# All four weight sums of the seven-product FFN units, from GpSimd to VectorE

## The chip, the cores and the metric

One core of a Trainium2 chip runs the whole program. The metric is the time of one execution on the device, in microseconds: the median of several runs. PE is TensorE, DVE is VectorE, ACT is ScalarE, POOL is GpSimd and SP is the engine that issues most loads.

## What is computed

Two layers of a decoder for 512 prompt tokens and 8 single-token sequences, 520 rows in all, in float32. Layer 0 has a gated linear recurrence with a pooling mixer, layer 1 a retention mixer. Each layer ends in a dense SwiGLU block, and only that block is touched here:

```python
def swiglu(h, w_gate, w_up, w_down):
    return (jax.nn.silu(h @ w_gate) * (h @ w_up)) @ w_down
...
        x = x + y
        x = x + swiglu(rms_norm(x, norm_ffn[i]), w_ffn_gate[i], w_ffn_up[i], w_ffn_down[i])
```

The model width is 1024, the hidden width 2816, that is 22 tiles of 128.

## The kernel before

**Precision.** Every weight and every activation is split into a high part (`fwhi`, `g_hi`, `hc_hi`) and a rest (`fwlo`, `g_lo`, `hc_lo`). ACT writes the high part by a copy that rounds, DVE the rest by a subtraction, and PE multiplies high by high, high by rest and rest by high.

**Units.** The SwiGLU block of a layer runs as 34 steps (`STEPS`). A "g" step makes the gate and up products of one hidden tile, a "d" step two output tiles from a part of the hidden tiles; the parts have 6, 8 and 8 tiles. The first three "g" steps are plain. The other 31 are units that get a 2 x 2 block product from seven products instead of eight: the weight blocks `a11`, `a12`, `a21`, `a22` (128 x 512 each; 128 x 384 in part 0) and four sums of them: S1 = a22 + a21, S2 = S1 + a11, S3 = a11 + a21, S4 = S2 + a12. PE's order is a11, S2, S1, S3, a12, a22, S4, each product 12 matmuls (9 in part 0); the first "d" unit of part 2 (`LATE`) has another order.

**Groups.** The seven weight operands are split in four groups: A (a11 and S2), B (S1), C (a22 and S3), D (a12 and S4). A, C and D are 1024 elements a partition, B is 512. For each group ACT writes `fwhi` (line 602) when PE has finished the same group of the unit before and the sums are there, and DVE then writes `fwlo` (line 1195). PE waits for `fwlo`.

**Order on DVE.** It is written out by hand in `ffn`, from line 1337 on. In the turn of unit s: `hidden` (`hb`, line 1262) where the step before is a "g" step; `fwlo` A of unit s+1; `added` (`vw`, line 1270), which adds two of PE's results to copies that ACT made; `fwlo` B; for a "g" step before, the rests of the hidden sums (`g_lo`, lines 1202 and 1207); for a "d" step, an addition into `x` (line 1282); `fwlo` C; `outputs` (`yb`, line 1276); for a "d" step two more additions into `x` (lines 1289 and 1291); `fwlo` D. PE's product a22 waits for `vw`. The same turn on ACT: a copy, `fwhi` A, a second copy, `fwhi` B, the high parts of hidden sums, a silu, `fwhi` C, `fwhi` D, a silu.

**Order on POOL.** Also by hand: sums S3 and S4 of unit s+1, the block sums of the hidden tiles (`tb`, from `hb`; one instruction after an even tile, three after an odd one), `last_output` (line 1756, after `vw`), sums S1 and S2 of unit s+2. A sum is one addition of 128 x 512 in line 1703. So POOL works one to two units ahead of `fwhi`.

**Loads.** SP loads a chunk of four raw blocks (1 MB) into one of two places as soon as the last `fwlo` of the chunk two before it is written.

Of the kernel before, what the change touches and what calls it, by code (L numbers as in the profile page):

```python
# [99 lines left out]
RAW_AT = {"a21": 0, "a11": 1, "a12": 2, "a22": 3}  # L100
SUM_AT = {"S1": 4, "S2": 5, "S3": 6, "S4": 7}
# [5 lines left out]
def source_of(s, name):  # L107
    return SUM_AT[name] if name in SUM_AT else RAW_AT[name] + 8 * (s % 2)

# [43 lines left out]
def build(nc, io):  # L153
# [13 lines left out]
    raw = [at(f"raw{i}", [P, W_FULL], F32, offset=WB + 16384 * i) for i in range(2)]  # L167
    whi = [at(f"whi{i}", [P, W_FULL], F32R, offset=WB + o) for i, o in enumerate((32768, 24576))]
    wlo = [at(f"wlo{i}", [P, W_FULL], F32R, offset=WB + o) for i, o in enumerate((40960, 8192))]
# [115 lines left out]
    with ExitStack() as ctx:  # L285
# [104 lines left out]
        def _(sp):  # L390
# [13 lines left out]
            def ffn(l):  # L404
                for s, step in enumerate(STEPS):
                    if s < 2:
                        sp.wait_ge(s_wlo, (C_OI, C_END)[l] + s - 1)
                    else:
                        sp.wait_ge(f_wlo, chunk_done(l, s - 2))
                    dst = wsum[:, 8 * (s % 2):8 * (s % 2) + 4, :]  # L410
# [57 lines left out]
        def _(act):  # L468
# [491 lines left out]
        def _(dve):  # L960
# [249 lines left out]
            def ffn(l):  # L1210
# [119 lines left out]
                take_plain(2, 0)  # L1330
                ffn_lo(l, 3, "A")
# [5 lines left out]
                for s in range(N_PLAIN, N_S):  # L1337
# [305 lines left out]
        def _(pool):  # L1643
# [44 lines left out]
            def ffn(l):  # L1688
                def weight_sums(s, names):
                    n = P * pairs_of(s)  # L1690
                    u = 4 * unit_of(l, s)
                    for name in names:
                        i = SUM_AT[name] - 3
                        if name == "S1":
                            pool.wait_ge(s_raw[s % 2], 8 * (((C_OI, C_END + N_S)[l] + s) - s % 2) + 16)
                            if s == N_PLAIN:
                                pool.wait_ge(s_mm, (M_OI, M_END)[l])
                        if s > N_PLAIN:
                            pool.wait_ge(f_wlo, weights_done(l, s - 1, {"S1": "B", "S2": "A", "S3": "C", "S4": "D"}[name]))
                        if name in ("S2", "S4"):  # L1700
                            pool.wait_ge(f_ws, u + (1 if name == "S2" else 2))
                        one, other = {"S1": ("a22", "a21"), "S2": ("S1", "a11"), "S3": ("a11", "a21"), "S4": ("S2", "a12")}[name]
                        pool.tensor_tensor(wsum[:, SUM_AT[name], 0:n], wsum[:, source_of(s, one), 0:n],  # L1703
                                           wsum[:, source_of(s, other), 0:n], ALU.add).then_inc(f_ws, 1)

# [68 lines left out]
                weight_sums(N_PLAIN, ("S1", "S2"))  # L1774
# [3 lines left out]
                weight_sums(N_PLAIN, ("S3", "S4"))  # L1778
                weight_sums(N_PLAIN + 1, ("S1", "S2"))
                for s in range(N_PLAIN, N_S):  # L1780
                    step = STEPS[s]
                    if s == LATE:
                        hid_after(STEPS[s - 1][1])
                    if s + 1 < N_S:
                        weight_sums(s + 1, ("S3", "S4"))
                    if STEPS[s - 1][0] == "g" and s != LATE:
                        hid_after(STEPS[s - 1][1])
                    last_output(s)
                    if s + 2 < N_S:
                        weight_sums(s + 2, ("S1", "S2"))  # L1790
# [91 lines left out]
        def _(pe):  # L1882
# [257 lines left out]
            def ffn(l):  # L2140
                n1 = 1 + 2 * l

                def plain(s, up):
# [307 lines left out]
def gate_up(gate, up):  # L2451

    g, u = (m.reshape(KT, P, FT, P) for m in (gate, up))
    return np.stack([u[0::2], g[0::2], g[1::2], u[1::2]]).transpose(3, 2, 0, 1, 4).reshape(FT, P, 4, 512)


def down_chunks(w, part):
# [3 lines left out]
    r = np.stack([d[0::2, :, :, 1], d[0::2, :, :, 0], d[1::2, :, :, 0], d[1::2, :, :, 1]])  # L2461
    return r.transpose(3, 2, 0, 1, 4).reshape(KT // 2, P, 4, (b - a) // 2 * P)
# [72 lines left out]
```

## Time and profile before

| | us |
|---|---|
| median of three runs | 1570.74 (1570.32 to 1570.91) |
| the profiled execution's own time | 1571.69 |
| its span, first to last instruction | 1570.2 |
| PE busy | 1438.6 (92%) |
| DVE busy | 1153.8 (73%) |
| ACT busy | 665.4 (42%) |
| POOL busy | 795.7 (51%) |
| granted TensorE clock, mean | 0.966 |

The profile is one execution recorded instruction by instruction. Busy time is the time in which an engine had an instruction running; matmuls are pipelined, so a busy PE is not a PE at its peak. A row of the timeline gives the start, the duration, the engine, the line, what is written from what, and in brackets how long the engine had been idle and which instruction ended that. A row with x2 or x3 covers that many instructions that follow each other directly. The units of layer 0 lie between about 259 and 627 us, those of layer 1 between about 1187 and 1550 us.

### The profile page before, as it was taken

How to read it: one execution, taken by the hardware profiler on the slowest of the kernel's cores; microseconds unless marked ns; L12 is line 12 of the kernel's file. 1: busy time of each engine (PE TensorE's matmuls, PEld its weight loads, DVE VectorE, ACT ScalarE, POOL GpSimd, SP SyncE). 2: the span in 40 equal slices, each digit the busy share in tenths (PEclk: the TensorE clock that was granted, in tenths of full speed). 3: DMA queues.
4: the chain of work that ended last, by engine and by line, in shares of the span. 5: the costliest groups of instructions: out<-in, count | busy, mean ns of one | idle time of the engine just before them, and what ended most of it. 6: DMA issues, size and time to landing. Idle time of an engine off the chain costs nothing.

```text
span 1570.2 us, 27623 instructions
## 1 busy us (share of the span) xinstructions
PE 1438.6 (92%) x11044; PEld 1378.3 (88%) x11044; DVE 1153.8 (73%) x1242; ACT 665.4 (42%) x975; POOL 795.7 (51%) x623
## 2 busy tenths in 40 slices
PE   6999997888899889999999999989997888998887
PEld 6989997888899888998989989879997887998887
DVE  6663569888888888475574764865389889888877
ACT  4432334444444444345263452553144444544443
POOL 5011258768877876103023030132268677868864
PEclk9999998999999999999999999999998999999998
DMA  6221121223223222545254362442221232222221
GB/s 225 81 94 52 56 80 54 72 90 108 81 82 108 81 81 91 213 141 201 81 208 147 112 216 94 173 162 81 80 81 54 81 108 82 81 82 106 82 81 55
DMA packets 34200, 166.52 MB, mean 106 GB/s; under 512 B 3776, under 2 KB 10192, under 8 KB 20272
## 3 DMA queue, kind: packets, MB, share of 16 engines
q1 hardware_dynamic: 23712, 126.90, 22.7%
q0 software_dynamic: 10384, 38.16, 6.9%
q8 instruction: 73, 1.20, 0.3%
q14 instruction: 31, 0.25, 0.0%
HBM read 140.46 MB, written 24.59 MB: 105 GB/s over the span
## 4 chain that ended last, share of the span: by engine, by line
PE 56%; DVE 20%; issue 9%; POOL 8%; ACT 5%; DMA 2%; DVEq 0%; ACTq 0%; POOLq 0%; SPq 0%
PE ps L1894 32%; DVE fwlo L1195 9%; PE ax L2205 6%; PE ps L2205 6%; POOL wsum L1703 3%; ACT fwhi L602 2%; PE ax L2304 2%; DMA wsum<-in_w_g 2%; DVE yb L1276 2%; POOL tb L1714 1%; DVE x L1291 1%; PE ax L2313 1%; DVE vw L1270 1%; DVE g_lo L1207 1%; PE ax L2286 1%
## 5 line engine op out<-in xcount | busy, mean ns | idle before, releaser
L1703 POOL TENSOR_TENSOR wsum<-wsum 128x512 f32<-128x512 f32 (+1 forms) x248 | 397.0, 1608 | 131.7 <-DVE fwlo L1195 97.2
L1195 DVE TENSOR_TENSOR fwlo<-wsum,fwhi 128x1024 fp32r<-128x1024 f32 (+3 forms) x260 | 393.5, 1521 | 64.3 <-ACT fwhi L602 63.7
L602 ACT ACTIVATE fwhi<-wsum 128x1024 fp32r<-128x1024 f32 (+3 forms) x260 | 239.6, 930 | 183.7 <-PE ax L2205 86.8
L2205 PE MATMUL ax<-hc_hi,fwhi 128*128 128x260 f32 x560 | 170.9, 305 | 62.6 <-DVE vw L1270 26.2
L2205 PEld LDWEIGHTS ax<-hc_hi,fwhi 128*128 128x128 f32 x560 | 113.4, 203 | 71.1 <-DVE fwlo L1195 50.4
L2205 PE MATMUL ax<-hc_hi,fwlo 128*128 128x260 f32 x560 | 166.8, 298 | 0.0
L2205 PE MATMUL ax<-hc_lo,fwhi 128*128 128x260 f32 x560 | 166.4, 297 | 0.0
L1838 POOL DMA_DIRECT2D out_ret_s<-sring x32 | 17.9, 559 | 280.1 <-DVE sring L1414 220.8
L1894 PE MATMUL ps<-hb_hi,whi 128*128 128x260 f32 x736 | 151.3, 287 | 0.0
L2205 PE MATMUL ps<-hc_hi,fwhi 128*128 128x260 f32 x504 | 143.8, 285 | 8.2 <-DVE vw L1270 8.2
L474 ACT ACTIVATE whi<-raw 128x2048 fp32r<-128x2048 f32 x42 | 80.3, 1911 | 161.8 <-PE ps L1894 155.4
L1894 PE MATMUL ps<-hb_hi,wlo 128*128 128x260 f32 x736 | 147.9, 282 | 0.0
L1894 PE MATMUL ps<-hb_lo,whi 128*128 128x260 f32 x736 | 147.8, 282 | 0.0
L2205 PE MATMUL ps<-hc_hi,fwlo 128*128 128x260 f32 x504 | 143.1, 284 | 0.0
L2205 PE MATMUL ps<-hc_lo,fwhi 128*128 128x260 f32 x504 | 142.7, 283 | 0.0
L963 DVE TENSOR_TENSOR wlo<-raw,whi 128x2048 fp32r<-128x2048 f32 x42 | 97.3, 2318 | 27.5 <-ACT whi L474 27.5
L1894 PEld LDWEIGHTS ps<-hb_hi,whi 128*128 128x128 f32 x736 | 113.5, 189 | 4.6 <-issue 3.9
L2205 PEld LDWEIGHTS ax<-hc_lo,fwhi 128*128 128x128 f32 x560 | 113.8, 203 | 0.0
L2205 PEld LDWEIGHTS ax<-hc_hi,fwlo 128*128 128x128 f32 x560 | 113.8, 203 | 0.0
L1894 PEld LDWEIGHTS ps<-hb_hi,wlo 128*128 128x128 f32 x736 | 113.4, 188 | 0.0
L1894 PEld LDWEIGHTS ps<-hb_lo,whi 128*128 128x128 f32 x736 | 113.2, 188 | 0.0
L2205 PE MATMUL ps<-g_hi,fwhi 128*128 128x260 f32 x308 | 90.6, 294 | 16.9 <-DVE fwlo L1195 11.6
(352 smaller groups left out, 3964.3 us busy)
## 6 DMA issues: line engine op xcount, KB each, us to landing
wsum<-in_w_g SPq DMA_DIRECT2D x44, 1024.0 KB, 4.8
raw<-in_w_oi SPq DMA_DIRECT2D x24, 1024.0 KB, 4.8
wsum<-in_w_c SPq DMA_DIRECT2D x16, 1024.0 KB, 4.8
sring<-in_ret_in POOLq DMA_DIRECT2D x32, 512.0 KB, 4.8
out_ret_s<-sring POOLq DMA_DIRECT2D x32, 512.0 KB, 3.0
raw<-in_w_e SPq DMA_DIRECT2D x8, 1024.0 KB, 4.8
raw<-in_w_oo SPq DMA_DIRECT2D x8, 1024.0 KB, 4.7
wsum<-in_w_d SPq DMA_DIRECT2D x8, 768.0 KB, 4.7
```

The lines of the kernel that those rows point to most:

```text
L474: act.activation(whi[slot][:, 0:size], raw[slot][:, 0:size], ACT.Copy).then_inc(s_whi, 1)
L602: act.activation(fwhi[:, slot:slot + n, 0:P * pairs_of(s)], src, ACT.Copy).then_inc(f_whi, 1)
L963: dve.tensor_tensor(wlo[slot][:, 0:size], raw[slot][:, 0:size], whi[slot][:, 0:size].bitcast(F32), ALU.subtract).then_inc(s_wlo, 1)
L1195: dve.tensor_tensor(fwlo[:, slot:slot + n, 0:P * pairs_of(s)], src, fwhi[:, slot:slot + n, 0:P * pairs_of(s)].bitcast(F32), ALU.subtract). ...
L1207: dve.tensor_tensor(lo_[:, slot, 3 + a:3 + e, :], t[:, a:e, :], hi_[:, slot, 3 + a:3 + e, :].bitcast(F32), ALU.subtract).then_inc(done, 1)
L1270: dve.tensor_tensor(vw[:], big[s % 2][:, 1:3, 0:HT], c2[:], ALU.add).then_inc(f_vw, 1)
L1276: dve.tensor_tensor(yb[:, 0:2, :], big[s % 2][:, 0:2, 0:HT], vw[:, 1:2, :].to_broadcast([P, 2, HT]), ALU.add).then_inc(f_cc, 1)
L1703: pool.tensor_tensor(wsum[:, SUM_AT[name], 0:n], wsum[:, source_of(s, one), 0:n], wsum[:, source_of(s, other), 0:n], ALU.add).then_inc(f_w ...
L1838: pool.dma_start(io["ret_s"][ds(4 * b + hh, 1)].rearrange("a p n -> p (a n)"), sring[:, b % 4, :, :].rearrange("p t n -> p (t n)")).then_i ...
L1894: ins = pe.matmul(dst[t], lhs(a, kw), rhs[b][:, kx, HT * t:HT * t + HT], start=(first and n == 0 and q == 0), stop=(last and n == len(ks_) ...
L2205: ins = pe.matmul(big[s % 2][:, bank, 0:HT], (fwhi, fwlo)[a][:, slot_of(s, name), P * p_:P * p_ + P], (high, low)[b][:, slot, operand, :], ...
L2304: ins = pe.matmul(ax[q % 2][:, P * j:NP_], v[:, j, P * q:P * q + P], p_[:, PROB_AT[j]:PROB_AT[j + 1]], start=(j == 0 and n == 0), stop=(j ...
```

## The change

The four sums leave POOL and become three DVE instructions. S1 and S3 share the operand a21, so one instruction adds it, broadcast, to a22 and a11, which for that purpose lie side by side in the raw chunk; S1 and S3 lie side by side in the result. S2 and S4 stay single additions. The three stand in DVE's order after `hidden` and ahead of `fwlo` A, for the unit after the current one; for the `LATE` unit after the hidden sums. The raw blocks are laid out in another order, the chunk is half as far from the next, and PE reads the plain "up" pair in the other order to fit.

```diff
-RAW_AT = {"a21": 0, "a11": 1, "a12": 2, "a22": 3}
-SUM_AT = {"S1": 4, "S2": 5, "S3": 6, "S4": 7}
+N_RAW = 4
+RAW_AT = {"a22": 0, "a11": 1, "a12": 2, "a21": 3}
+SUM_AT = {"S1": 8, "S3": 9, "S2": 10, "S4": 11}
...
-                    act.wait_ge(f_ws, 4 * unit_of(l, s) + max(SUM_AT[n] - 3 for n in GROUP_OF[group] if n in SUM_AT))
+                    act.wait_ge(f_ws, 3 * unit_of(l, s) + {"A": 2, "B": 1, "C": 1, "D": 3}[group])
...
+            def weight_sums(l, s):
+
+                n, u = P * pairs_of(s), unit_of(l, s)
+                a = N_RAW * (s % 2)
+                dve.wait_ge(s_raw[s % 2], 8 * (((C_OI, C_END + N_S)[l] + s) - s % 2) + 16)
+                if s == N_PLAIN:
+                    dve.wait_ge(s_mm, (M_OI, M_END)[l])
+                else:
+                    dve.wait_ge(f_wlo, chunk_done(l, s - 1))
+                dve.tensor_tensor(wsum[:, SUM_AT["S1"]:SUM_AT["S3"] + 1, 0:n], wsum[:, a:a + 2, 0:n],
+                                  wsum[:, a + 3:a + 4, 0:n].to_broadcast([P, 2, n]), ALU.add).then_inc(f_ws, 1)
+                dve.wait_ge(f_ws, 3 * u + 1)
+                dve.tensor_tensor(wsum[:, SUM_AT["S2"], 0:n], wsum[:, SUM_AT["S1"], 0:n],
+                                  wsum[:, source_of(s, "a11"), 0:n], ALU.add).then_inc(f_ws, 1)
+                dve.wait_ge(f_ws, 3 * u + 2)
+                dve.tensor_tensor(wsum[:, SUM_AT["S4"], 0:n], wsum[:, SUM_AT["S2"], 0:n],
+                                  wsum[:, source_of(s, "a12"), 0:n], ALU.add).then_inc(f_ws, 1)
...
                     if before[0] == "g" and s > N_PLAIN:
                         hidden(s - 1)
+                    if s != LATE and more:
+                        weight_sums(l, s + 1)
                     if s == LATE:
                         hid(before[1], ("second", "second_sums"))
+                        weight_sums(l, s + 1)
                         first_half(s)
...
-                weight_sums(N_PLAIN, ("S3", "S4"))
-                weight_sums(N_PLAIN + 1, ("S1", "S2"))
                 for s in range(N_PLAIN, N_S):
                     step = STEPS[s]
-                    if s == LATE:
-                        hid_after(STEPS[s - 1][1])
-                    if s + 1 < N_S:
-                        weight_sums(s + 1, ("S3", "S4"))
-                    if STEPS[s - 1][0] == "g" and s != LATE:
+                    if STEPS[s - 1][0] == "g":
                         hid_after(STEPS[s - 1][1])
                     last_output(s)
-                    if s + 2 < N_S:
-                        weight_sums(s + 2, ("S1", "S2"))
```

How the instructions of DVE and POOL stand, at the two places that the prediction speaks of. First DVE in the middle of the "g" units, one turn before (from `hb` to the next `hb`; line 1195 is `fwlo`, in turn A, B, C, D):

```order
279 L1262 TENSOR_TENSOR hb<-yb,sg 128x520
280 L1195 TENSOR_TENSOR fwlo<-wsum,fwhi 128x1024
281 L1270 TENSOR_TENSOR vw<-ps,c_79 128x520
282 L1195 TENSOR_TENSOR fwlo<-wsum,fwhi 128x512
283 L1202 SCALAR_TENSOR_TENSOR g_lo<-hb,g_hi 128x520
284 L1207 TENSOR_TENSOR g_lo<-tb,g_hi 128x780
285 L1195 TENSOR_TENSOR fwlo<-wsum,fwhi 128x1024
286 L1276 TENSOR_TENSOR yb<-ps,vw 128x520
287 L1195 TENSOR_TENSOR fwlo<-wsum,fwhi 128x1024
```

And the same kind of turn of the changed kernel (lines 1215, 1218 and 1221 are the sums, line 1203 is `fwlo`):

```order
306 L1288 TENSOR_TENSOR hb<-yb,sg 128x520
307 L1215 TENSOR_TENSOR wsum<-wsum 128x1024
308 L1218 TENSOR_TENSOR wsum<-wsum 128x512
309 L1221 TENSOR_TENSOR wsum<-wsum 128x512
310 L1203 TENSOR_TENSOR fwlo<-wsum,fwhi 128x1024
311 L1296 TENSOR_TENSOR vw<-ax,c_79 128x520
312 L1203 TENSOR_TENSOR fwlo<-wsum,fwhi 128x512
```

Three additions now stand between `hb` and `fwlo` A; the rest of the turn is as before. In the "d" units DVE goes, before, from `fwlo` C by `yb` and the two additions into `x` to `fwlo` D and A, which follow each other directly (x2), and to `vw`:

```order
338 L1276 TENSOR_TENSOR yb<-ps,vw 128x520
339 L1289 TENSOR_TENSOR x<-x,yb 128x260
340 L1291 TENSOR_TENSOR x<-x,yb 128x520
341 L1195 TENSOR_TENSOR fwlo<-wsum,fwhi 128x1024 x2
342 L1270 TENSOR_TENSOR vw<-ax,c_79 128x520
```

and in the changed kernel:

```order
399 L1302 TENSOR_TENSOR yb<-ps,vw 128x520
400 L1315 TENSOR_TENSOR x<-x,yb 128x260
401 L1317 TENSOR_TENSOR x<-x,yb 128x520
402 L1203 TENSOR_TENSOR fwlo<-wsum,fwhi 128x1024
403 L1215 TENSOR_TENSOR wsum<-wsum 128x1024
404 L1218 TENSOR_TENSOR wsum<-wsum 128x512
405 L1221 TENSOR_TENSOR wsum<-wsum 128x512
406 L1203 TENSOR_TENSOR fwlo<-wsum,fwhi 128x1024
407 L1296 TENSOR_TENSOR vw<-ax,c_79 128x520
```

There the sums come between D and A.

## Rows read from the trace of the kernel before

**Rows 1.** The page: span, and the group of the sums (busy us, mean ns).

```profile
span 1570.2 us, 27623 instructions
...
L1703 POOL TENSOR_TENSOR wsum<-wsum 128x512 f32<-128x512 f32 (+1 forms) x248 | 397.0, 1608 | 131.7 <-DVE fwlo L1195 97.2
```

**Rows 2.** Busy time by stretch (us, then each engine): layer 0's first to last `vw`.

```profile
267.97:620.99 353.02, 314.66 (x2424) 306.20 (x2424) 305.79 (x277) 163.32 (x266) 270.59 (x189) 0.96 0.24 85
```

**Rows 3.** Timeline of DVE, a "d" unit of part 1: start, duration.

```profile
485.36 0.68 DVE L1270 TENSOR_TENSOR vw<-ps,c 128x520 f32<-128x520 f32 x1
...
487.05 0.41 DVE L1282 TENSOR_TENSOR x<-x,ps 128x260 f32<-128x260 f32 x1
488.99 1.23 DVE L1195 TENSOR_TENSOR fwlo<-wsum,fwhi 128x1024 fp32r<-128x1024 f32 x1 [1.53 <-ACT fwhi L602]
490.13 0.69 DVE L1276 TENSOR_TENSOR yb<-ps,vw 128x520 f32<-128x520 f32 x1
490.86 0.80 DVE L1289 TENSOR_TENSOR x<-x,yb 128x260 f32<-128x260 f32 x1
491.58 1.79 DVE L1291 TENSOR_TENSOR x<-x,yb 128x520 f32<-128x520 f32 x1
493.29 3.46 DVE L1195 TENSOR_TENSOR fwlo<-wsum,fwhi 128x1024 fp32r<-128x1024 f32 x2
496.67 0.69 DVE L1270 TENSOR_TENSOR vw<-ax,c 128x520 f32<-128x520 f32 x1
```

**Rows 4.** Timeline of POOL, the same unit.

```profile
489.22 5.30 POOL L1703 TENSOR_TENSOR wsum<-wsum 128x512 f32<-128x512 f32 x3 [1.49 <-DMA wsum<-in_w_g]
```

**Rows 5.** Timeline of ACT, the same unit: `fwhi` C.

```profile
487.90 1.06 ACT L602 ACTIVATE fwhi<-wsum 128x1024 fp32r<-128x1024 f32 x1 [4.44 <-PE ps L2205]
```

**Rows 6.** Timeline of DVE, an even and an odd "g" unit.

```profile
400.50 0.69 DVE L1262 TENSOR_TENSOR hb<-yb,sg 128x520 f32<-128x520 f32 x1
...
410.37 1.80 DVE L1262 TENSOR_TENSOR hb<-yb,sg 128x520 f32<-128x520 f32 x1
412.09 2.31 DVE L1195 TENSOR_TENSOR fwlo<-wsum,fwhi 128x1024 fp32r<-128x1024 f32 x1
414.33 0.69 DVE L1270 TENSOR_TENSOR vw<-ps,c 128x520 f32<-128x520 f32 x1
...
415.54 1.23 DVE L1202 SCALAR_TENSOR_TENSOR g_lo<-hb,g_hi 128x520 fp32r<-128x520 f32 x1
418.31 1.86 DVE L1207 TENSOR_TENSOR g_lo<-tb,g_hi 128x780 fp32r<-128x780 f32 x1 [1.54 <-ACT g_hi L617]
420.09 2.31 DVE L1195 TENSOR_TENSOR fwlo<-wsum,fwhi 128x1024 fp32r<-128x1024 f32 x1
...
424.77 0.69 DVE L1262 TENSOR_TENSOR hb<-yb,sg 128x520 f32<-128x520 f32 x1
```

**Rows 7.** Timeline of POOL, the odd "g" unit: first of its three `tb`.

```profile
413.29 1.72 POOL L1711 TENSOR_TENSOR tb<-hb,tb 128x260 f32<-128x260 f32 x1
```

**Rows 8.** Timeline of DVE, the "d" units of part 0.

```profile
313.98 0.69 DVE L1270 TENSOR_TENSOR vw<-ax,c 128x520 f32<-128x520 f32 x1
...
325.48 0.96 DVE L1195 TENSOR_TENSOR fwlo<-wsum,fwhi 128x768 fp32r<-128x768 f32 x1 [1.37 <-ACT fwhi L602]
...
353.50 0.68 DVE L1270 TENSOR_TENSOR vw<-ax,c 128x520 f32<-128x520 f32 x1
```

**Rows 9.** Timeline of PE: gaps before a22 (idle time in brackets).

```profile
293.17 0.44 PE L2205 MATMUL ax<-hc_hi,fwhi 128*128 128x260 f32 x1 [1.84 <-DVE vw L1270]
...
404.18 0.36 PE L2205 MATMUL ax<-hc_hi,fwhi 128*128 128x260 f32 x1 [1.85 <-DVE vw L1270]
...
1500.46 0.36 PE L2205 MATMUL ax<-hc_hi,fwhi 128*128 128x260 f32 x1 [1.84 <-DVE vw L1270]
```

**Rows 10.** Busy time by stretch behind two of them; third from the end: granted clock.

```profile
293.40:296.60 3.20, 3.20 (x16) 3.20 (x16) 2.26 (x3) 0.91 (x3) 2.85 (x3) 0.50 0.09 33
404.20:408.20 4.00, 4.00 (x33) 4.00 (x34) 2.88 (x5) 2.46 (x4) 3.66 (x3) 1.00 0.13 53
```

More of the change, by code:

```diff
@@ L107, in source_of, with plain_source @@
 def source_of(s, name):
-    return SUM_AT[name] if name in SUM_AT else RAW_AT[name] + 8 * (s % 2)
+    return SUM_AT[name] if name in SUM_AT else RAW_AT[name] + N_RAW * (s % 2)
+PLAIN_AT = {"up": (0, 3), "gate": (1, 2)}
+def plain_source(s, group):
+    return [N_RAW * (s % 2) + i for i in PLAIN_AT[group]]
 def slot_of(s, name):
@@ L166, in build @@
     fwlo = fixed("fwlo", [P, 7, 512], F32R)
-    raw = [at(f"raw{i}", [P, W_FULL], F32, offset=WB + 16384 * i) for i in range(2)]
+    raw = [at(f"raw{i}", [P, W_FULL], F32, offset=WB + 8192 * i) for i in range(2)]
     whi = [at(f"whi{i}", [P, W_FULL], F32R, offset=WB + o) for i, o in enumerate((32768, 24576))]
-    wlo = [at(f"wlo{i}", [P, W_FULL], F32R, offset=WB + o) for i, o in enumerate((40960, 8192))]
+    wlo = [at(f"wlo{i}", [P, W_FULL], F32R, offset=WB + o) for i, o in enumerate((40960, 16384))]
     X_OFF = cursor[0]
@@ L409, in ffn @@
                         sp.wait_ge(f_wlo, chunk_done(l, s - 2))
-                    dst = wsum[:, 8 * (s % 2):8 * (s % 2) + 4, :]
+                    dst = wsum[:, N_RAW * (s % 2):N_RAW * (s % 2) + N_RAW, :]
                     if step[0] == "g":
@@ L585, in ffn_hi @@
                 if s < N_PLAIN:
-                    slot, first, step = PLAIN_SLOT[s, group], 8 * (s % 2) + (group == "gate"), 1 if group == "gate" else 3
+                    slot, at_ = PLAIN_SLOT[s, group], plain_source(s, group)
                     act.wait_ge(s_raw[s % 2], 8 * (((C_OI, C_END + N_S)[l] + s) - s % 2) + 16)
@@ L591, in ffn_hi @@
                         act.wait_ge(f_tile, 2 * N_PLAIN * l + {(1, "up"): 1, (2, "gate"): 2, (2, "up"): 3}[s, group])
-                    src, n = wsum[:, first:first + step + 1:step, :], 2
+                    src, n = wsum[:, at_[0]:at_[1] + 1:at_[1] - at_[0], :], 2
                 else:
@@ L1188, in ffn_lo @@
                 if s < N_PLAIN:
-                    slot, first, step = PLAIN_SLOT[s, group], 8 * (s % 2) + (group == "gate"), 1 if group == "gate" else 3
-                    src, n = wsum[:, first:first + step + 1:step, :], 2
+                    slot, at_ = PLAIN_SLOT[s, group], plain_source(s, group)
+                    src, n = wsum[:, at_[0]:at_[1] + 1:at_[1] - at_[0], :], 2
                 else:
@@ L1330, in ffn @@
                 take_plain(2, 0)
+                weight_sums(l, N_PLAIN)
                 ffn_lo(l, 3, "A")
@@ L1688, in ffn @@
             def ffn(l):
[L1689 to L1704, printed above, removed]
                 def first_sum(b, t, done):
@@ L1773, in ffn @@
                 hid_first(0)
-                weight_sums(N_PLAIN, ("S1", "S2"))
                 h_sums(2)
@@ L2157, in plain @@
                             pe.wait_ge(s_hlo, 8 * n1 + k + 1)
-                        j = (k % 2) if not up else k % 2
+                        j = (k + up) % 2
                         for q, (a, b) in enumerate(((0, 0), (0, 1), (1, 0))):
@@ L2453, in gate_up @@
     g, u = (m.reshape(KT, P, FT, P) for m in (gate, up))
-    return np.stack([u[0::2], g[0::2], g[1::2], u[1::2]]).transpose(3, 2, 0, 1, 4).reshape(FT, P, 4, 512)
+    return np.stack([u[1::2], g[0::2], g[1::2], u[0::2]]).transpose(3, 2, 0, 1, 4).reshape(FT, P, N_RAW, 512)
 def down_chunks(w, part):
@@ L2460, in down_chunks @@
     d = w.reshape(FT, P, KT // 2, 2, P)[a:b]
-    r = np.stack([d[0::2, :, :, 1], d[0::2, :, :, 0], d[1::2, :, :, 0], d[1::2, :, :, 1]])
-    return r.transpose(3, 2, 0, 1, 4).reshape(KT // 2, P, 4, (b - a) // 2 * P)
+    r = np.stack([d[1::2, :, :, 1], d[0::2, :, :, 0], d[1::2, :, :, 0], d[0::2, :, :, 1]])
+    return r.transpose(3, 2, 0, 1, 4).reshape(KT // 2, P, N_RAW, (b - a) // 2 * P)
 def tables():
```

## The prediction

> **What bounds the kernel now.** I read the page first, for the span and for the work that moves [rows 1]: 248 additions on GpSimd, 397 us of its time in a span of 1570.2 us. The reader is to see that this cannot simply be subtracted: what counts is what the additions do to the engines that set the pace. The busy time by stretch comes next [rows 2]. In layer 0's stretch of seven-product units (first to last `vw`, 30 intervals in 353.0 us; layer 1 is alike) PE is busy 89% and VectorE 87%: neither is alone the bound. A unit of 84 matmuls at full clock takes 84 x 0.121 = 10.2 us (33 in 4.00 us) [rows 10], while a unit lasts about 11.8 us, so some 1.5 us a unit is waiting. That is all the change can win.
>
> The timeline of VectorE shows what is waited for. In a steady "d" unit [rows 3] everything hangs in one loop: `vw` lets PE run `a22`; ACT then makes `fwhi` C; VectorE does `fwlo` C, `yb`, the two additions into `x`, `fwlo` D, `fwlo` A and the next `vw`. The steps from 485.36 are 3.63, 1.14, 0.73, 0.72, 1.71 and 3.38, together 11.31 us. Now compare durations: `x` of 260 takes 0.41 undisturbed (487.05) and 0.80 in the loop; `x` of 520 takes 1.79, though 520 elements can take 0.69 (400.50) [rows 6]; C takes 1.23, D and A together 3.46. Just there GpSimd runs three sums in a row, 5.30 us [rows 4]. A VectorE instruction with two SBUF inputs waits until a GpSimd sum that came first is through, and the other way round: about 1.1 us each time. So **the sums cost VectorE time already**.
>
> In a pair of "g" units [rows 6] it is the same: `hb` 1.80, A 2.31, C 2.31, and `g_lo` of 780 starts after an idle 1.54 us because GpSimd, held up by sums, has made `tb` late. An even and an odd unit (400.50 to 410.37, 410.37 to 424.77) last 9.87 + 14.40 = 24.27 us.
>
> **The change, part by part.** *Removed:* four GpSimd sums a unit. The last 0.08 of a row lie under the next one (C: 1.23, yet `yb` starts 1.14 later), so undisturbed steps are 1.14 (1024 elements), 0.61 (520) and 0.33 (260). For the "d" loop that is 0.39 + 1.10 + 1.10 = 2.59 us off: 11.31 - 2.59 = 8.72 us.
>
> *Added to the same loop:* three VectorE additions between D and A. No row shows them; the nearest are other two-input fp32 instructions of equal length. S1 with S3 in one instruction is 1024 elements, 1.23 (C) [rows 3]; S2 and S4 are 512, about 0.69 (520) [rows 6]. The first waits for D to be written, 0.12 more than back to back (`yb` to `x`: 0.73 instead of 0.61). S2 waits for S1: 1.23 + 0.04. When S2 is written (0.69), ACT, which sits at `fwhi` A, starts 0.03 later, takes 1.06 [rows 5], and `fwlo` A follows 0.03 later. S4 runs under ACT's 1.06 and costs nothing; without that cover it would cost 0.6. So D to A grows by 0.12 + 1.27 + 0.69 + 0.03 + 1.06 + 0.03 = 3.20 us, and the loop is 8.72 + 3.20 = **11.92 us, 0.61 more than before**. The point is ACT's turn: before, S2 of the next unit was ready long ahead; now `fwhi` A stands inside VectorE's loop. Queued behind it on VectorE are A, `vw` and B, and PE's `a22` waits for `vw`. Seven such intervals a layer: +4.3 us.
>
> *"g" units.* Undisturbed, the loop is `hb` 0.61, A 1.14, `vw` to C 3.63, C 1.14, `yb` 0.61, D 1.14: 8.27 us, two of them 16.54; the sums now cost 24.27 - 16.54 = 7.73 a pair. Afterwards GpSimd still makes `tb` from `hb`, and `hb` stands right before the sums. S1 with S3 starts first (0.61 after `hb`), then GpSimd's waiting instruction gets in and costs VectorE 0.54 (`g_lo` of 520: 1.23 instead of 0.69) [rows 6], then S2 starts at 2.29, ACT ends `fwhi` A at 4.07, A starts at 4.10, the next `vw` at 5.24. That is the even unit: 5.24 + 3.63 + 2.89 = 11.76. In the odd unit GpSimd has three such instructions (the first of them now at 413.29 [rows 7]); they get in after S1, S2 and S4, A starts at 4.58, and the unit lasts 12.24. Pair: 24.00, 0.27 less; nine pairs a layer: -2.4 us. So the large gain is given back almost entirely.
>
> *Part-0 units* (384 columns). Four intervals take 39.5 us now (313.98 to 353.50) [rows 8]. With 768 elements at 0.96 the loop is 3.06 + 0.88 + 0.73 + 0.33 + 0.61 + 0.88, then 2.58 for the sums and ACT, then 0.88: 9.94, twice; the last two, whose neighbours have 512 columns, 10.8 and 11.6. Together 42.3: +2.8 us.
>
> *The first unit of part 2*, in its other order, has the sums ahead of B, D and A. No row prices that; bounds are 0 and 3.20, and I take 1.2, nearer to 0 since VectorE waits there for other reasons too. *The start of a layer*: three sums come onto VectorE before the first A, four GpSimd sums of about 1.1 come off; I take 0, bounds -3.2 and +3.2. *DMA:* the loads keep their trigger, two chunks back, and land well before the sums. The new layout and column order cost nothing: no instruction is added for them.
>
> Per layer -2.4 + 2.8 + 4.3 + 1.2 = +5.9, both +12 us.
>
> *The clock.* Where PE's gap before a matmul group is 1.8 us or so, the granted clock sometimes falls to 0.50, the 1.2 GHz level: behind the gap of 1.84 us that ends at 293.17 it was 0.50, behind that of 1.85 us ending at 404.18 it stayed at 1.00 [rows 9, 10]. Of 14 gaps of 1.77 to 1.93 us in the units (the first and the last also stand there) nine were followed by a fall. Afterwards all of PE's gap stands at one place, before `a22`: 12.24 - 10.2 = 2.0 us in odd units, 1.7 in "d" units, 2.3 in part 0. I expect about 16 falls, 18 now; the number hardly changes, but each would now lengthen the very matmuls that the loop waits for. In 3.20 us at 0.50 there are 16 matmuls instead of 26, 1.2 us lost; bounds 0 and 1.2 each, I take 0.5: 16 x 0.5 = +8 us.
>
> Sum: +20 us on this execution, whose own time is 1571.69 us (span 1570.2 and 1.5 around it). The median is 0.95 lower; I put the 20 on the median: **1590 us**.
>
> **Rivals.**
> 1. *Faster, the small GpSimd instructions do not get in between.* If VectorE's three additions run without a break, A starts 0.48 earlier in an even and 0.96 earlier in an odd unit: pair 22.56, -1.7 a pair, -15.4 a layer, +8.3 for the rest, -14 for both; PE's gaps shrink to 1.1 us and the falls of the clock with them, some -5. About 1552 us. It decides at who asks first after S1. Against it: in [rows 3, 6] the waiting engine always gets its turn.
> 2. *Faster still, only the work counts.* If `fwhi` A fits beside other work, a pair is 16.54 + 2 x 2.58 = 21.7 us (three additions with their waits, 2.58), -2.6 a pair, nothing on the "d" loop: -23 a layer, about 1525 us. The Trainium skill says something like it: its page "Perfetto Trace Analysis", section "Optimizing GPSIMD Operations", prefers other engines because GpSimd is generally slower; [rows 3, 4] agree on the price of one addition (1.8 us there, some 0.7 here), but say nothing of the order.
> 3. *No change.* What is taken off the port comes back as VectorE work. The same page, section "Optimizing Scalar/DVE Operations", speaks against this change: moving work between GpSimd and VectorE might not help since they share an SBUF read port. By that the time stays at 1571 us; the "g" pairs here agree (24.27 and 24.00), the "d" loop does not. Also here: the sums stay where they were. The order of instructions excludes that.
> 4. *Slower, the clock.* If a fall hits every second unit with the full 1.2 us: 15 x 1.2 a layer, 36 in all, with the 12 some 48: 1619 us. For it: all of PE's gap now falls on the loop.
>
> **How the numbers follow.** Forecast (1575 to 1605) 0.52, rival 1 0.18, rival 2 0.06, rival 3 0.11, rival 4 0.13. About 0.2% can be told from no change. Faster 0.24, same 0.11, slower 0.52 + 0.13 = 0.65. The range takes in rival 1 and the clock's upper case: 1550 to 1618; left out are rival 2 and what lies beyond rival 4, some 0.15. The likeliest case alone has 1575 to 1605.
>
> **What would show it.** Right: GpSimd's busy time falls by about 400 us; `fwlo` of 1024 mostly 1.2 us; VectorE idle about 0.4 us before each A, released by ACT's `fwhi`; "d" intervals near 11.9, "g" near 11.8 and 12.2; PE's gaps all before `a22`, released by `vw`. Wrong: S2 starting 1.27 us after S1 with no GpSimd instruction between (rival 1); A following S4 without idle time (rival 2); many stretches of granted clock 0.50 on `a22` (rival 4). Sums that take far more than 1.23 or 0.69 us would break the added term itself.

## The result, and the profile after

The changed kernel takes 1591.92 us (median of four runs, 1591.81 to 1595.93); the kernel before took 1570.53 beside it. The ratio is 1.0146, with an interval of 1.0127 to 1.0165: slower by 1.5%, as forecast (1590, range 1550 to 1618).

The page of the changed kernel: span, busy time by engine, and the shares of the chain that ended last.

```profile
span 1590.3 us, 27441 instructions
PE 1428.9 (90%) x11044; PEld 1374.4 (86%) x11044; DVE 1155.7 (73%) x1428; ACT 662.5 (42%) x975; POOL 407.1 (26%) x375
PE 52%; DVE 24%; issue 12%; ACT 9%; POOL 3%; DMA 0%; DVEq 0%; ACTq 0%; SPq 0%; POOLq 0%
```

GpSimd is busy 389 us less, and VectorE, which has taken over 161 us of sums of 512 columns (next fence), is busy no longer than before (1153.8, then 1155.7). What it gains is the waiting for GpSimd that used to be counted inside its own instructions: all its `fwlo` together took 393.5 us before and 288.9 after, by the pages. The gain on that side is real. But the span grew by 20.1 us, and on the chain VectorE's share rose from 20% to 24% and ACT's from 5% to 9%, while GpSimd's fell from 8% to 3%.

The groups of instructions, different shapes kept apart (after the bar: busy us, mean ns; then idle time before them and what ended it): `fwlo` and `fwhi` of 1024 elements and the three sums.

```profile
L1203 DVE TENSOR_TENSOR fwlo<-wsum,fwhi 128x1024 fp32r<-128x1024 f32 x174 | 224.1, 1291 | 91.1 <-ACT fwhi L610 90.2
L610 ACT ACTIVATE fwhi<-wsum 128x1024 fp32r<-128x1024 f32 x174 | 183.8, 1059 | 331.4 <-DVE wsum L1218 167.2 <-PE ps L2209 86.5 <-PE ax L2209 76.0
L1215 DVE TENSOR_TENSOR wsum<-wsum 128x1024 f32<-128x1024 f32 x54 | 65.8, 1219 | 1.5
L1218 DVE TENSOR_TENSOR wsum<-wsum 128x512 f32<-128x512 f32 x54 | 51.1, 946 | 1.8
L1221 DVE TENSOR_TENSOR wsum<-wsum 128x512 f32<-128x512 f32 x54 | 44.3, 820 | 1.8
```

The second line is the new wait: ACT stands idle for 167.2 us until S2 (line 1218) is written. That counts all of ACT's idle time since its last instruction, so not all of it is loss. Before, when GpSimd made the sums one to two units ahead, the same instructions waited 18.7 us for any sum; the same view of the kernel before:

```profile
L602 ACT ACTIVATE fwhi<-wsum 128x1024 fp32r<-128x1024 f32 x174 | 181.6, 1056 | 156.7 <-PE ax L2205 76.6 <-PE ps L2205 61.3 <-POOL wsum L1703 18.7
```

The timeline of VectorE in a steady "d" unit, which answers to [rows 3]:

```profile
479.65 0.69 DVE L1296 TENSOR_TENSOR vw<-ax,c 128x520 f32<-128x520 f32 x1
...
483.28 1.22 DVE L1203 TENSOR_TENSOR fwlo<-wsum,fwhi 128x1024 fp32r<-128x1024 f32 x1 [2.00 <-ACT fwhi L610]
484.42 0.69 DVE L1302 TENSOR_TENSOR yb<-ax,vw 128x520 f32<-128x520 f32 x1
485.15 0.43 DVE L1315 TENSOR_TENSOR x<-x,yb 128x260 f32<-128x260 f32 x1
485.50 0.69 DVE L1317 TENSOR_TENSOR x<-x,yb 128x520 f32<-128x520 f32 x1
486.11 1.22 DVE L1203 TENSOR_TENSOR fwlo<-wsum,fwhi 128x1024 fp32r<-128x1024 f32 x1
487.43 1.22 DVE L1215 TENSOR_TENSOR wsum<-wsum 128x1024 f32<-128x1024 f32 x1
488.69 0.69 DVE L1218 TENSOR_TENSOR wsum<-wsum 128x512 f32<-128x512 f32 x1
489.41 0.69 DVE L1221 TENSOR_TENSOR wsum<-wsum 128x512 f32<-128x512 f32 x1
490.56 1.23 DVE L1203 TENSOR_TENSOR fwlo<-wsum,fwhi 128x1024 fp32r<-128x1024 f32 x1 [0.46 <-ACT fwhi L610]
491.70 0.69 DVE L1296 TENSOR_TENSOR vw<-ps,c 128x520 f32<-128x520 f32 x1
```

The additions into `x` take 0.43 and 0.69 where they took 0.80 and 1.79: the waiting for GpSimd is gone. From D to A it is now 4.45 us, and before A VectorE idles 0.46, released by ACT. ACT's timeline has its turn, `fwhi` A, of the unit before and of this one:

```profile
477.41 1.06 ACT L610 ACTIVATE fwhi<-wsum 128x1024 fp32r<-128x1024 f32 x1 [4.01 <-DVE wsum L1218]
...
489.47 1.06 ACT L610 ACTIVATE fwhi<-wsum 128x1024 fp32r<-128x1024 f32 x1 [4.01 <-PE ps L2209]
```

And PE's timeline shows the wait for the late `vw` behind it:

```profile
492.54 0.36 PE L2209 MATMUL ps<-g_hi,fwhi 128*128 128x260 f32 x1 [1.74 <-DVE vw L1296]
```

ACT's two turns have the same idle time of 4.01 us, but one is put down to the sum and one to PE: `fwhi` A needs both. The step from S2 to S4 is 0.72, so S2 is through at 489.41, and `fwhi` A starts 0.06 later. The unit from `vw` to `vw` lasts 12.05 us, against 11.31.

The timeline of VectorE in an odd "g" unit, which answers to [rows 6]:

```profile
414.27 0.69 DVE L1288 TENSOR_TENSOR hb<-yb,sg 128x520 f32<-128x520 f32 x1
414.88 1.22 DVE L1215 TENSOR_TENSOR wsum<-wsum 128x1024 f32<-128x1024 f32 x1
416.13 1.12 DVE L1218 TENSOR_TENSOR wsum<-wsum 128x512 f32<-128x512 f32 x1
417.29 1.12 DVE L1221 TENSOR_TENSOR wsum<-wsum 128x512 f32<-128x512 f32 x1
418.44 1.66 DVE L1203 TENSOR_TENSOR fwlo<-wsum,fwhi 128x1024 fp32r<-128x1024 f32 x1
420.02 0.69 DVE L1296 TENSOR_TENSOR vw<-ps,c 128x520 f32<-128x520 f32 x1
```

The timeline of GpSimd beside it:

```profile
415.04 1.66 POOL L1724 TENSOR_TENSOR tb<-hb,tb 128x260 f32<-128x260 f32 x1 [5.41 <-DVE hb L1288]
416.67 1.19 POOL L1725 TENSOR_TENSOR tb<-hb 128x260 f32<-128x260 f32 x1
417.83 1.19 POOL L1727 TENSOR_TENSOR tb<-hb,tb 128x260 f32<-128x260 f32 x1
```

The three small GpSimd instructions take turns with S2, S4 and A, each of which is 0.43 longer than undisturbed (1.12 for 0.69, 1.66 for 1.23). They fill ACT's turn, so A follows S4 without idle time here. An even unit lasts 11.85 us and an odd one 12.28 (11.76 and 12.24 forecast).

Busy time from the first to the last `vw` of layer 0, answering to [rows 2], and behind two of PE's gaps of 1.95 us (the third number from the end is the granted clock):

```profile
266.39:632.45 366.06, 313.13 (x2438) 307.57 (x2437) 308.91 (x363) 162.04 (x266) 89.19 (x72) 0.96 0.24 82
279.90:283.10 3.20, 3.20 (x18) 3.20 (x19) 2.35 (x3) 0.92 (x1) 0.91 (x1) 0.58 0.00 0
396.80:400.00 3.20, 3.20 (x27) 3.20 (x28) 2.87 (x4) 1.17 (x2) 0.97 (x1) 1.00 0.00 0
```

The units of layer 0 took 13.0 us more, those of layer 1 9.7 (361.75 for 352.06); all the rest of the span together 2.6 less. So the time was lost in the units.

### The profile page after: what moved, and what is told of

Same layout as the page of the kernel before. It is cut to its first block, busy times and chain, and to the rows that moved or that the text cites. A ratio compares the mean times of both kernels' runs of the same rounds, so it can differ in the third digit from the quotient of the medians.

```text
span 1590.3 us, 27441 instructions
## 1 busy us (share of the span) xinstructions
PE 1428.9 (90%) x11044; PEld 1374.4 (86%) x11044; DVE 1155.7 (73%) x1428; ACT 662.5 (42%) x975; POOL 407.1 (26%) x375
## 4 chain that ended last, share of the span: by engine, by line
PE 52%; DVE 24%; issue 12%; ACT 9%; POOL 3%; DMA 0%; DVEq 0%; ACTq 0%; SPq 0%; POOLq 0%
PE ps L1898 32%; ACT fwhi L610 7%; DVE fwlo L1203 6%; PE ax L2209 5%; PE ps L2209 5%; DVE wsum L1215 4%; DVE wsum L1218 4%; DVE vw L1296 2%; PE ax L2308 2%; DVE yb L1302 2%; PE ax L2317 1%; PE ax L2290 1%; PE ax L2232 1%; PE ax L2329 1%; PE ax L1916 1%
## 5 line engine op out<-in xcount | busy, mean ns | idle before, releaser
L1203 DVE TENSOR_TENSOR fwlo<-wsum,fwhi 128x1024 fp32r<-128x1024 f32 (+3 forms) x260 | 288.9, 1114 | 101.6 <-ACT fwhi L610 100.6
L2209 PE MATMUL ax<-hc_hi,fwhi 128*128 128x260 f32 x560 | 164.2, 293 | 44.8 <-DVE vw L1296 25.4
L2209 PE MATMUL ps<-hc_hi,fwhi 128*128 128x260 f32 x504 | 147.4, 292 | 32.6 <-DVE vw L1296 32.6
L2209 PE MATMUL ax<-hc_hi,fwlo 128*128 128x260 f32 x560 | 162.4, 290 | 0.0
L2209 PE MATMUL ax<-hc_lo,fwhi 128*128 128x260 f32 x560 | 162.2, 290 | 0.0
L1769 POOL TENSOR_TENSOR yb<-vw 128x260 f32<-128x260 f32 x62 | 67.4, 1087 | 355.7 <-DVE vw L1296 344.7
L2209 PE MATMUL ps<-hc_hi,fwlo 128*128 128x260 f32 x504 | 146.6, 291 | 0.0
L2209 PEld LDWEIGHTS ps<-hc_hi,fwhi 128*128 128x128 f32 x504 | 98.5, 196 | 35.8 <-DVE fwlo L1203 35.8
L2209 PEld LDWEIGHTS ax<-hc_lo,fwhi 128*128 128x128 f32 x560 | 109.9, 196 | 0.0
L2209 PEld LDWEIGHTS ax<-hc_hi,fwlo 128*128 128x128 f32 x560 | 109.5, 195 | 0.0
```

What stands on the lines that cost most here:

```text
L1769: pool.tensor_tensor(yb[:, 2, :], vw[:, 1, :], vw[:, 0, :], ALU.add).then_inc(f_c22, 1)
L2209: ins = pe.matmul(big[s % 2][:, bank, 0:HT], (fwhi, fwlo)[a][:, slot_of(s, name), P * p_:P * p_ + P], (high, low)[b][:, slot, operand, :], ...
```

## The experiments

**My theory:** before, the sums cost time because VectorE's two-input instructions wait for GpSimd's; after, because they and ACT's `fwhi` A stand inside VectorE's loop. It is the place that decides. **The rivals:** only the amount of VectorE's work counts; something else in the change (the layout, the loads, the single instruction for two sums) makes the difference. All edits are against the changed kernel unless said otherwise; ratios are to the kernel before, which took 1571.64 us beside the first four kernels (split, further ahead, no sums, layout) and 1570.77 beside the others.

**The sums in four instructions.** S1 and S3 are no longer one instruction; S2 is written before S3 begins.

```diff
-                dve.tensor_tensor(wsum[:, SUM_AT["S1"]:SUM_AT["S3"] + 1, 0:n], ...
+                one("S1", "a22", "a21")
+                one("S2", "S1", "a11", 1)
+                one("S3", "a11", "a21")
+                one("S4", "S2", "a12", 2)
```

> The changed kernel with the fused instruction split: S1, S2, S3, S4 as four additions in that order at the same place. Theory (the loop over fwhi A sets the pace): S2 is ready 0.5 us sooner because S1 alone is 512 elements, so ACT starts fwhi A sooner; S3 and S4 then take 0.15 us more than ACT covers. About -0.4 us in a "d" and in an even "g" interval, nothing in an odd one: some -7 us a layer, 1578 us (1570 to 1585), although VectorE has 62 instructions more. Rival (VectorE's amount of work sets the pace): one more instruction a unit costs about 0.1 us, 1592 to 1598 us.

Measured: 1565.18 us, ratio 0.9961 (0.9943 to 0.9978): 27 us below the changed kernel, more than the 14 I expected, and a little faster than before. The timeline of VectorE in a "d" unit shows why:

```profile
468.06 1.22 DVE L1203 TENSOR_TENSOR fwlo<-wsum,fwhi 128x1024 fp32r<-128x1024 f32 x1
469.38 2.62 DVE L1218 TENSOR_TENSOR wsum<-wsum 128x512 f32<-128x512 f32 x4
472.00 1.23 DVE L1203 TENSOR_TENSOR fwlo<-wsum,fwhi 128x1024 fp32r<-128x1024 f32 x1
```

A follows the sums without idle time: S3 and S4 now run under ACT's turn. From the first sum to A it takes 2.62 us, where the changed kernel takes 3.13 (487.43 to 490.56). The unit lasts 11.53, that is 0.52 less, and an even "g" unit 11.30, 0.55 less, for the 0.4 that I had put on each; an odd one gains nothing (12.36). What I had left out are the four intervals of part 0, which lost 3.7 and 2.6 us in the two layers, and the granted clock, which fell 9 times in the units instead of 13. And the single instruction saved VectorE almost nothing in the first place: its three sums take 2.67 us (487.43 to 490.10) against 2.62 for the four. So fusing two sums made the one that is waited for later and nothing shorter. The Trainium skill says in its page "Perfetto Trace Analysis", section "Optimizing Scalar/DVE Operations", both that grouping helps a saturated engine and that, where an engine causes bubbles on others without being saturated, breaking instructions up may let work finish sooner. VectorE is busy 73% of the span here, and 84% in the units of layer 0 (308.91 of 366.06 us); the second sentence is the one that the runs bear out.

**Group A without S2.** The operand that should be S2 is read from the raw block a21, so `fwhi` A has nothing to wait for; all sums are still made.

```diff
+GROUP_READ = dict(GROUP_OF, A=("a11", "a21"))
...
-                    act.wait_ge(f_ws, 3 * unit_of(l, s) + {"A": 2, "B": 1, "C": 1, "D": 3}[group])
+                    if group == "A":
+                        act.wait_ge(s_raw[s % 2], ...)
+                    else:
+                        act.wait_ge(f_ws, 3 * unit_of(l, s) + {"B": 1, "C": 1, "D": 3}[group])
```

> The changed kernel with all its sums in their place, but group A reads the raw block a21 in place of S2, so that part of the computation is wrong and fwhi A need not wait for the sums. VectorE does exactly the same work. Theory (ACT's turn inside the loop): from D to A then come only the three additions, about 2.7 instead of 3.2 us; -0.46 in "d" and even "g" intervals, little in odd ones, and fewer falls of the clock: 1568 us (1562 to 1580). Rival (VectorE's amount of work): 1592 us.

Measured: 1564.36 us, ratio 0.996 (0.9949 to 0.9972). With the same instructions on VectorE, 27.6 us go when ACT's copy for group A no longer waits for S2. From the first sum to A:

```profile
475.50 1.23 DVE L1219 TENSOR_TENSOR wsum<-wsum 128x1024 f32<-128x1024 f32 x1
...
478.10 1.22 DVE L1207 TENSOR_TENSOR fwlo<-wsum,fwhi 128x1024 fp32r<-128x1024 f32 x1
```

That is 2.60 us, as in the run before. Two different edits, one that hides ACT's turn and one that takes it out of the loop, give the same time within 1 us: ACT's turn in the loop, with the falls of the clock that go with it (8 here, 13 in the changed kernel), is worth about 27 us, more than the 20 that the change lost.

**All sums on VectorE, one unit further ahead.** S1 and S2 of unit s+2 are made ahead of `fwlo` C of unit s+1, S3 behind it, S4 behind D.

```diff
-                        weight_sums(l, s + 1)
...
+                    if ahead:
+                        weight_sums(l, s + 2, ("S1", "S2"))
                     if more:
                         ffn_lo(l, s + 1, "C")
+                    if ahead:
+                        weight_sums(l, s + 2, ("S3",))
...
                     if more and s != LATE:
                         ffn_lo(l, s + 1, "D")
+                    if ahead:
+                        weight_sums(l, s + 2, ("S4",))
```

> The changed kernel with all four sums on VectorE, but made one unit further ahead: S1 and S2 in front of fwlo C, where VectorE waits for PE and ACT anyway, S3 behind C and S4 behind D. Theory (place, not work): fwhi A no longer waits inside the loop; the "d" loop is 8.7 plus two additions of 0.6 to 0.7, about 10.1 us, so PE's 10.2 us decides there, "g" units 10.3 to 11: some 1.0 to 1.4 us off each of 60 intervals, 1520 us (1505 to 1550). Rival (VectorE's amount of work): the same additions and one instruction more, 1590 to 1600 us.

Measured: 1532.64 us, ratio 0.9757 (0.973 to 0.9784). The same four sums on the same engine, 59 us below the changed kernel: an even "g" unit lasts 10.0 us, a "d" unit about 11, where I had PE's 10.2. In the "d" units the sums wait for the load of the next chunk, which I had not counted:

```profile
464.89 1.49 DVE L1219 TENSOR_TENSOR wsum<-wsum 128x512 f32<-128x512 f32 x2 [1.37 <-DMA wsum<-in_w_g]
```

The odd "g" units stay long, 12.34:

```profile
409.39 0.97 DVE L1231 TENSOR_TENSOR g_lo<-tb,g_hi 128x780 fp32r<-128x780 f32 x1 [1.54 <-ACT g_hi L625]
410.28 1.48 DVE L1219 TENSOR_TENSOR wsum<-wsum 128x512 f32<-128x512 f32 x2
```

There `g_lo` waits 1.54 us, and the sums that could have been made in that time stand behind it.

**The same, with S1 and S2 put into that wait.** In the "g" units they are made between the two `g_lo`.

```diff
-                            hid_after(before[1])
+                            hid_after(before[1], early)
...
-                    if ahead:
-                        weight_sums(l, s + 2, ("S1", "S2"))
+                    if before[0] != "g" or s == LATE:
+                        early()
```

> The kernel with the sums ahead, with S1 and S2 moved once more: in "g" units they stand between the rest of hb and the rest of tb, where VectorE idles 1.5 us in odd units because GpSimd makes three tb. Theory: odd intervals fall from 12.3 to about 10.9 us, even ones stay at 10.0: 9 x 1.4 a layer, 1508 us (1500 to 1522). Rival (GpSimd's tb set the odd unit whatever VectorE does meanwhile, or the load of the chunk lands too late there): 1525 to 1535 us.

Measured: 1524.31 us, ratio 0.9709 (0.9684 to 0.9735). This is the fastest of the complete kernels, but it gained 8 us where I expected some 25: the time lies above my range and just below the rival's. The same place in its trace, VectorE and then GpSimd:

```profile
402.04 1.25 DVE L1226 SCALAR_TENSOR_TENSOR g_lo<-hb,g_hi 128x520 fp32r<-128x520 f32 x1
403.30 2.30 DVE L1219 TENSOR_TENSOR wsum<-wsum 128x512 f32<-128x512 f32 x2
405.52 0.96 DVE L1231 TENSOR_TENSOR g_lo<-tb,g_hi 128x780 fp32r<-128x780 f32 x1
...
402.69 1.20 POOL L1739 TENSOR_TENSOR tb<-hb,tb 128x260 f32<-128x260 f32 x1
403.85 1.20 POOL L1781 TENSOR_TENSOR yb<-vw 128x260 f32<-128x260 f32 x1
```

The idle time is gone, but the two sums take 2.30 us instead of 1.48, while GpSimd's last `tb` and its `yb` run beside them: the hole was there because GpSimd was at work, and whoever fills it shares with GpSimd. Odd units come to 11.64 instead of 12.34, and the first unit of part 2 in layer 0 lasts 19.88 instead of 18.80 (in layer 1 it stays at 18.8). What may hold this kernel next stands on its page:

```profile
L1219 DVE TENSOR_TENSOR wsum<-wsum 128x512 f32<-128x512 f32 (+1 forms) x248 | 179.7, 727 | 42.5 <-DMA wsum<-in_w_g 21.2
```

The sums, asked for one unit earlier than in the changed kernel, wait 42.5 us, half of it for the loads of the "g" steps' weights: the load starts only when its place is free. In the run before it was 41.5 us. What this wait costs was not tried.

**No sums.** Each product that should use a sum reads a raw block.

```diff
-                    act.wait_ge(f_ws, 3 * unit_of(l, s) + {"A": 2, "B": 1, "C": 1, "D": 3}[group])
+                    act.wait_ge(s_raw[s % 2], ...)
...
-                    if s != LATE and more:
-                        weight_sums(l, s + 1)
```

> The changed kernel without any weight sum: the products that use a sum read a raw block in its place, so that part of the computation is left out. Theory (before, the sums cost VectorE time through the shared port; now, they cost it as work in the loop): without them the loops are 8.7 and about 9 us and PE's 10.2 us decides, 60 x 1.7 us off the changed kernel: 1490 us (1475 to 1510). Then the sums on GpSimd had cost some 80 us and on VectorE 100. Rival (the sums on GpSimd were hidden and only their move costs): about 1570 us.

Measured: 1452.17 us, ratio 0.9243 (0.9218 to 0.9268), 23 us below the low end that I had given. But for the first two units of part 2, every interval between units of 512 columns lasts 10.08 to 10.11 us, and from 343.98 to 434.90 us PE has no idle time at all (busy 90.92 us): PE alone sets the pace. So the sums cost 118 us on GpSimd and 140 on VectorE, against which the 20 us of the change are a small difference of two large prices.

**No sums, but four additions a unit on GpSimd that nobody reads.** The edit is to the kernel without sums.

```diff
+                    if N_PLAIN < s < N_S - 2:
+                        spare((2, 3))
...
                     last_output(s)
+                    if N_PLAIN < s < N_S - 2:
+                        spare((0, 1))
```

> The kernel without weight sums, with four additions of 128 x 512 a unit on GpSimd whose results nobody reads and nobody waits for. Theory (the shared port: a VectorE instruction with two SBUF inputs and a GpSimd addition wait for each other): the loops that had fallen under PE's 10.1 us grow again by up to four times 1.1 us less what was idle: 1500 to 1560 us. Rival (sums on GpSimd cost only by the waits for their results): 1452 us as without them.

Measured: 1550.69 us, ratio 0.9875 (0.9849 to 0.9902), 98.5 us above the kernel without them, though no engine waits for the results of these additions (they stand in 28 of a layer's 31 units). VectorE's timeline in a "d" unit of the kernel without sums:

```profile
442.35 0.43 DVE L1299 TENSOR_TENSOR x<-x,yb 128x260 f32<-128x260 f32 x1
442.70 0.69 DVE L1301 TENSOR_TENSOR x<-x,yb 128x520 f32<-128x520 f32 x1
443.31 1.22 DVE L1205 TENSOR_TENSOR fwlo<-wsum,fwhi 128x1024 fp32r<-128x1024 f32 x1
```

And with the additions on GpSimd, whose own row comes last:

```profile
450.81 0.80 DVE L1299 TENSOR_TENSOR x<-x,yb 128x260 f32<-128x260 f32 x1
451.54 1.79 DVE L1301 TENSOR_TENSOR x<-x,yb 128x520 f32<-128x520 f32 x1
453.25 2.35 DVE L1205 TENSOR_TENSOR fwlo<-wsum,fwhi 128x1024 fp32r<-128x1024 f32 x2
...
446.55 6.22 POOL L1770 TENSOR_TENSOR wsum<-wsum 128x512 f32<-128x512 f32 x4
```

The durations 0.80 and 1.79 are those of [rows 3] again. This shows the first half of the theory by itself: VectorE is held up though nobody waits for a sum. Not all of the 98 us need be that, for GpSimd's `tb` come behind these additions in its order, and VectorE waits for what ACT makes of `tb`. In an odd "g" unit it does:

```profile
364.27 1.85 DVE L1217 TENSOR_TENSOR g_lo<-tb,g_hi 128x780 fp32r<-128x780 f32 x1 [1.53 <-ACT g_hi L627]
```

VectorE's idle time before this instruction is 24.9 us over the program, 5.2 in the kernel without sums. So of the 118 us that the sums cost before, about 98 are what GpSimd's additions do by running, either by holding VectorE up or by making `tb` late; how the 98 divide was not told apart. Nor was the cause of the other 20: these additions, unlike the sums, wait for no load, and nobody waits for them.

**More work on VectorE where it waits.** Two additions of 512 elements that nobody reads, in each unit, just ahead of `fwlo` C.

```diff
+                    if more and s > N_PLAIN:
+                        for t in (t0, t1):
...
+                            dve.tensor_tensor(t[:, 0:512], rstd[:, 0:512], rstd[:, 0:512], ALU.add).then_inc(s_odc, 1)
+                            more_sums[0] += 1
                     if more:
                         ffn_lo(l, s + 1, "C")
```

> The changed kernel with two more VectorE additions of 512 elements a unit, whose results nobody reads, in front of fwlo C, where VectorE waits for PE and ACT. Theory (place, not work): nothing in "d" units (2.0 us idle there), 0.2 to 0.5 in even "g" units (1.1 idle), about 1.0 in odd ones (0.3 idle): +24 us, 1615 us (1602 to 1628). Rival (VectorE's amount of work sets the pace): 58 x 1.25 us more, 1664 us.

Measured: 1614.23 us, ratio 1.0281 (1.0254 to 1.0308), 22 us above the changed kernel. Its page gives VectorE 1234.3 us, 78.6 more than after; 72% of that was hidden. In a "d" unit it is hidden wholly:

```profile
483.93 1.50 DVE L1403 TENSOR_TENSOR t<-rstd 128x512 f32<-128x512 f32 x2
486.02 1.23 DVE L1203 TENSOR_TENSOR fwlo<-wsum,fwhi 128x1024 fp32r<-128x1024 f32 x1 [0.59 <-ACT fwhi L610]
```

The 1.50 us fill VectorE's wait for ACT, of which 0.59 is left, and the unit lasts 12.06 as without them. An even "g" unit grows from 11.85 to 12.64, and an odd one stays at 12.29: that is not the split that I expected (0.2 to 0.5, and 1.0). The total came out all the same in part because the clock fell 18 times in the units instead of 13, so its closeness to 1615 is luck. The profiled execution took 1607.12 us, the lowest of the five. Still, most of the added work is hidden. So the amount of work is not what decides, as the rival has it.

**The layout alone.** The kernel before, sums on GpSimd, with the changed kernel's layout, chunk distance and order of the plain "up" pair.

```diff
-RAW_AT = {"a21": 0, "a11": 1, "a12": 2, "a22": 3}
-SUM_AT = {"S1": 4, "S2": 5, "S3": 6, "S4": 7}
+N_RAW = 4
+RAW_AT = {"a22": 0, "a11": 1, "a12": 2, "a21": 3}
+SUM_AT = {"S1": 8, "S3": 9, "S2": 10, "S4": 11}
```

> The kernel before, sums on GpSimd in the old order, with the changed kernel's layout of raw blocks and sums and PE's changed order of the plain up pair. Theory: the layout costs nothing, 1570.5 us within 3. Rival (part of the 20 us comes from the layout, addresses or strides): 1575 to 1590 us.

Measured: 1570.1 us, ratio 1.0002 (0.9983 to 1.002). The layout costs nothing that can be told within 0.2%; what the change does to the time comes from the move of the sums.

## Why the prediction was right, step by step

*The sums cost VectorE time already:* right. The additions that nobody reads bring back the 0.80 and 1.79 us of the additions into `x`, and 98 us in all, with what late `tb` add to it.

*The "d" loop,* forecast 11.92, was 12.05 us. The loop without GpSimd's sums came out as worked out (0.73, 0.35 and 0.61 for `yb` and the two additions). What was too small by 0.13 lies in the hand-overs: D to S1 1.32 for 1.26, and S2 to A 1.87 for 1.81. The seven intervals of a layer cost +7.6 and +6.5 us for +4.3; besides the 0.13, this is because not all lasted 11.31 before: the second of part 1 took 10.19 and 10.39 in the two layers, and 12.06 after.

*ACT's turn as the point:* right, and shown twice (27 us each). But "S4 runs under ACT's 1.06 and costs nothing" was only half of what could be had: S3 could have run there as well, had it not shared an instruction with S1. I took that instruction as given and did not ask what it costs.

*"g" units:* 11.85 and 12.28 for 11.76 and 12.24, a pair 24.13 for 24.00; before, most pairs lasted 24.3 to 24.6. In the odd unit the turns fell otherwise than I put them: the wait for GpSimd's third instruction came after A's start, not before it, so that A starts 4.17 us after `hb` instead of 4.58 and then takes 1.66: the wait lies inside A. For the unit it is the same. Over all 18 "g" intervals of a layer the difference was +0.3 and -0.8 us, where I had -2.4: I had multiplied one pair by nine, and the pairs where parts meet differ, as do the clock's falls among them.

*Part 0:* +5.1 and +4.0 us for +2.8. Steady units were 10.03 for 9.94 (whose terms add up to 9.95); the last, at the passage to 512 columns, 12.68 for 11.6, with PE idle 3.18 us in it.

*The first unit of part 2:* 17.87 and 17.89 us for 17.83 and 17.91 before. The 1.2 for the sums was right, but nothing was taken off against it. In layer 0 the stretch from the last `g_lo` to `vw`, in which the sums stand, lasts 7.02 us (589.75 to 596.77) where it was 5.77 (583.41 to 589.18), 1.25 more; the stretch from the `vw` before to that `g_lo` lasts 10.85 where it was 12.06, 1.21 less. Layer 1 has the same, +1.27 and -1.29. In that earlier stretch GpSimd's sums are gone, and a fall of the clock that stood in it before is not there after; the two were not told apart.

*The start of a layer, the loads, the layout,* forecast 0: outside the units the span changed by -2.6 us in all, and the layout alone by nothing that can be told.

*The clock:* the sum had +8 for it, 16 falls of 0.5 each. By windows of 1 us there are 13 stretches of lower granted clock between the first and the last `vw` of the layers after, and 15 before (the 18 of the prediction is too many). A fall costs more than 0.5: "g" units with one last 13.06 instead of 11.85, that is 1.2, the upper bound. But falls lengthened units before, too. Summing how much such units exceed their like gives, as a rough estimate, about 11 us after and 8 before, a net of some 3. The step failed in that it priced the falls after without taking off what they cost before. The units brought about +20 otherwise, where the sum had +12, and the rest of the span -2.6, where it had 0: errors of some +8, -5 and -3 cancel. That the total came within 2 us of 1590 is luck; that it lies in the range is not.

*The rivals.* Rival 1 needed the small GpSimd instructions not to get in between; they do. (Its 0.48 and 0.96 should be 0.41 and 0.89 by the prediction's own steps, S2 coming 1.27 after S1; that makes it about 1554 us.) Rival 2 needed `fwhi` A to fit beside other work; in the changed kernel VectorE waits 0.46 us for it in the "d" units. With the sums one unit further ahead its condition holds, and the time, 1532.64 us, is near its 1525. That the amount of work by itself does not decide is shown by that run too, which does the same sums in 59 us less, and by the run of more work. Rival 3, no change, falls with the ratio itself: the move brought anything between a loss of 21 us and a gain of 46, by where the sums stand. Rival 4 needed a fall of the clock in every second unit; there were 13 in 60. Behind rival 3 stood the Trainium skill's page "Perfetto Trace Analysis", section "Optimizing Scalar/DVE Operations", by which such a move might not help because the two engines share a read port. The runs agree that they get in each other's way (0.80 and 1.79 us for 0.43 and 0.69), and show that this alone does not decide the sign.

## What to carry to other kernels

Before work goes to an engine that sets the pace, find in its timeline a hole where it waits anyway, and check in the other engines' timelines why the hole is there; the same four sums cost 140 us between D and A in three instructions, 113 there in four, 80 one unit further ahead, and 72 in the best place found. Work whose result another engine has to process before it comes back should be made one unit earlier, or first, with the independent rest behind it to cover that turn. Putting two operations into one instruction delays whatever waits for the first of them; with 2.67 us against 2.62 for separate ones, it bought nothing here.

## What the runs showed of the hardware that I had not expected

Work on GpSimd that nobody waits for is not free: 224 additions without any reader lengthened the program by 98 us, about 0.44 us each. That is more than the 72 us that all the real sums cost on VectorE in the best place found.

With the sums on VectorE, the clock's falls came less often as the units became shorter: 18 stretches with more work, 13 in the units of the changed kernel, 9 with the sums in four instructions, 3 with the sums further ahead, 2 with the wait filled in. The kernel before does not fit in, with 15 in shorter units than the changed kernel's. And the length of PE's gap alone does not tell: after 1.95 us the clock fell at 279.76 and stayed at 396.72 (the two windows in the section on the result), and after none of the nine gaps of 1.73 or 1.74 us in the "d" units did it fall. What else decides was not tried.
